# Time mix of an RWKV layer inside a three-layer block: another order of the small products, and y summed in PSUM

**Trace summary.** One profiled execution on the slowest core, in us unless ns is written; L12 is line 12 of the kernel. 1 busy time (PEld: TensorE's weight loads), 2 busy tenths in 40 slices (PEclk: granted clock), 3 DMA queues, 4 the chain that ended last, 5 costly groups with the idle time before them and its releaser, 6 DMA issues. The chain is left out here.

```text
span 2547.0 us, 32582 instructions
## 1 busy us (share of the span) xinstructions
PE 2224.2 (87%) x13786; PEld 1627.7 (64%) x13786; DVE 1172.0 (46%) x1828; ACT 899.3 (35%) x1398; POOL 165.3 (6%) x175
## 2 busy tenths in 40 slices
PE   8999999976999886799999989977897878888875
PEld 8777888855766775577888867766876333333331
DVE  4457565347465565576664341846545211111112
ACT  5344443237653222453443244644323111111111
POOL 0000000000001110000000000000420111101111
PEclk9899999988999887799999999975898899999988
DMA  5122222322210101122222323120114899999996
GB/s 204 67 78 88 85 97 90 96 87 91 83 67 13 20 15 51 58 100 83 99 88 87 107 83 124 66 67 14 30 40 188 353 419 418 409 407 401 405 411 235
DMA packets 107542, 377.27 MB, mean 148 GB/s; under 512 B 55008, under 2 KB 55792, under 8 KB 68736
## 3 DMA queue, kind: packets, MB, share of 16 engines
q1 hardware_dynamic: 85264, 294.34, 31.4%
q10 hardware_dynamic: 9744, 69.21, 6.5%
q0 software_dynamic: 12384, 11.58, 1.5%
HBM read 375.31 MB, written 27.53 MB: 158 GB/s over the span
## 5 line engine op out<-in xcount | busy, mean ns | idle before, releaser
L599 PE MATMUL ps<-xh,wh 128*128 128x512 f32 x1224 | 488.6, 399 | 61.4 <-DVE wl L563 41.5
L600 PE MATMUL ps<-xl,wh 128*128 128x512 f32 x1224 | 484.4, 396 | 0.0
L601 PE MATMUL ps<-xh,wl 128*128 128x512 f32 x1224 | 483.3, 395 | 0.0
L563 DVE TENSOR_TENSOR wl<-raw,wh 128x2048 fp32r<-128x2048 f32 (+2 forms) x123 | 255.1, 2074 | 280.3 <-ACT wh L557 280.3
L3626 PE MATMUL ps<-egu,XT 128*64 128x512 f32 x1088 | 273.8, 661 | 84.6 <-DMA egu<-e_up 79.0
L599 PEld LDWEIGHTS ps<-xh,wh 128*128 128x128 f32 x1224 | 234.6, 192 | 123.3 <-DVE wl L563 50.4
L601 PEld LDWEIGHTS ps<-xh,wl 128*128 128x128 f32 x1224 | 234.4, 191 | 50.3
L600 PEld LDWEIGHTS ps<-xl,wh 128*128 128x128 f32 x1224 | 235.1, 192 | 48.8 <-issue 0.2
L3626 PEld LDWEIGHTS ps<-egu,XT 128*64 128x64 f32 x1088 | 94.6, 151 | 240.3 <-issue 229.0
L557 ACT ACTIVATE wh<-raw 128x2048 fp32r<-128x2048 f32 (+2 forms) x123 | 212.7, 1730 | 90.4 <-PE ps L1082 69.2
L3644 DVE TENSOR_TENSOR HIDT<-ps,SIL 128x256 f32<-128x256 f32 x34 | 14.4, 425 | 351.7 <-ACT SIL L3636 351.7
(11 more groups left out here) (558 smaller groups left out, 3468.6 us busy)
## 6 DMA issues: line engine op xcount, KB each, us to landing
egu<-e_gate SPq DMA_DIRECT2D x68, 1024.0 KB, 14.1
egu<-e_up SPq DMA_DIRECT2D x68, 1024.0 KB, 24.9
ed<-e_down ACTq DMA_DIRECT2D x64, 1024.0 KB, 11.0
raw<-up SPq DMA_DIRECT2D x44, 1024.0 KB, 4.9
raw<-down SPq DMA_DIRECT2D x32, 704.0 KB, 4.1
raw<-rwkv_kr SPq DMA_DIRECT2D x8, 1024.0 KB, 4.8
raw<-in_dn SPq DMA_DIRECT2D x8, 1024.0 KB, 4.9
raw<-sgu_v SPq DMA_DIRECT2D x4, 1024.0 KB, 10.2
```

The lines of the kernel that those rows point to most:

```text
L563: e.tensor_tensor(K.WL[s][:, 0:n], K.RAW[r][:, 0:n], K.WH[s][:, 0:n].bitcast(F32), SUB).then_inc(*K.w_low.mark(i))
L599: e.matmul(o, h[:, q, k], x_high[:, k], start=k == 0, stop=False)
L600: e.matmul(o, h[:, q, k], x_low[:, k], start=False, stop=False)
L601: last = e.matmul(o, l[:, q, k], x_high[:, k], start=False, stop=k == KT - 1)
```

**Timings so far.**

- time, median of 3 (lowest to highest): 2534.87 us (2534.08 to 2547.94)
- profiled execution: its span: 2547.0 us
- PE, VectorE, ScalarE busy over the span: 2224.2, 1172.0, 899.3 us
- first to last product of the steps, in the trace: 841.6 to 1051.6 us
- granted TensorE clock from 945 to 985 us, and from 985 to 1000 us: 0.62, 1.00 of full speed

**Task.**

```python
def wkv7_scan(r, w, k, v, a, b):
    """S_t = S_{t-1} diag(w_t) + (S_{t-1} a_t) b_t^T + v_t k_t^T ; y_t = S_t r_t."""
    def step(state, inp):
        r_t, w_t, k_t, v_t, a_t, b_t = inp
        sa = jnp.einsum('bhvk,bhk->bhv', state, a_t)
        state = (state * w_t[:, :, None, :]
                 + sa[..., None] * b_t[:, :, None, :]
                 + v_t[..., None] * k_t[:, :, None, :])
        y_t = jnp.einsum('bhvk,bhk->bhv', state, r_t)
        return state, y_t
```

**Change tried.** In a step, the four products that RH needs go first, and those of y with the old state follow behind the signal to VectorE. The products of the new state are signalled before the y products with VU begin. Both parts of y are now summed in one bank of PSUM, and ScalarE copies the sum to AR, where VectorE had copied the first part to Y1 and added the second. The state's products move from bank 3 to bank 2. In the front two banks are taken at a time and the two heads of a pair alternate product by product; ScalarE and VectorE read the banks in that order. The products of AKV alternate between the two halves of the rows. Waits on the signal "s" for a quarter's last y become waits on "y" (left out below where nothing else changes).

```diff
...
@@ -1605,6 +1605,12 @@
     return K.sets[q % 3]
+def head_items(v):
+
+    hl = 2 * (v // 4) + v % 2
+    return slice(4 * hl, 4 * hl + 4), v // 2 % 2
+
+
 def turned_keys(K, q, c):
     return (K.B if c else K.KB)[:, 2 * q:2 * q + 2].rearrange("p a (b k) -> p (a b) k", k=256)
@@ -1672,17 +1678,20 @@
         v += 1
         return solve_bank(f"f{q}", v - 1)
-    for hl in range(4):
-        j, r = 2 * q + hl // 2, 64 * (hl % 2)
+    for jl in range(2):
         for c in range(2):
-            b = take()
+            bs = [take(), take()]
             own, across = slice(64 * c, 64 * c + 64), slice(64 - 64 * c, 128 - 64 * c)
             for n in range(4):
                 f = 128 * n + 64 * c
                 for left, p in ((K.KB, own), (K.B, across)):
-                    last = e.matmul(K.ps[p, b, 128 * n:128 * n + 128].rearrange("p (a j) -> p a j", a=2), left[r:r + 64, j, f:f + 64],
-                                    K.AR[r:r + 64, :, j, f:f + 64], start=True, stop=True)
-            last.then_inc(*K.solve_sum.mark(q, 2 * hl + c))
+                    for par in range(2):
+                        r = slice(64 * par, 64 * par + 64)
+                        last = e.matmul(K.ps[p, bs[par], 128 * n:128 * n + 128].rearrange("p (a j) -> p a j", a=2),
+                                        left[r, 2 * q + jl, f:f + 64], K.AR[r, :, 2 * q + jl, f:f + 64], start=True, stop=True)
+                        if n == 3 and left is K.B:
+                            last.then_inc(*K.solve_sum.mark(q, 4 * jl + 2 * c + par))
+            yield
             yield
     for c in range(2):
         for jl in range(2):
@@ -1700,8 +1709,8 @@
         b = take()
         for nl in range(2):
             n = 2 * half + nl
-            for h in (0, 64):
-                for hl in range(4):
+            for hl in range(4):
+                for h in (0, 64):
                     jl, par = hl // 2, hl % 2
                     f = 128 * (2 * q + jl) + 64 * par
                     c0 = 256 * nl + 128 * par + 64 * jl
@@ -1718,15 +1727,13 @@
     if q > 1:
         e.wait_ge(*K.diag_out(f"rw{q - 2}", 7))
         e.wait_ge(*K.pool_solve(q - 2, "masked", 1, 5))
-    for hl in range(4):
-        it = slice(4 * hl, 4 * hl + 4)
-        for c in range(2):
-            v = 2 * hl + c
-            across = slice(64 - 64 * c, 128 - 64 * c)
-            o = K.ps[:, solve_bank(s, v)].rearrange("p (n a j) -> p n a j", n=4, a=2)
-            e.wait_ge(*K.solve_sum(q, v))
-            e.activation(MT[across, it], o[across, :, 0], ACT.Copy).then_inc(*K.act_solve.mark(q, "m", v))
-            yield
+    for v in range(8):
+        it, c = head_items(v)
+        across = slice(64 - 64 * c, 128 - 64 * c)
+        o = K.ps[:, solve_bank(s, v)].rearrange("p (n a j) -> p n a j", n=4, a=2)
+        e.wait_ge(*K.solve_sum(q, v))
+        e.activation(MT[across, it], o[across, :, 0], ACT.Copy).then_inc(*K.act_solve.mark(q, "m", v))
+        yield
     yield
     e.wait_ge(*K.solve_sum(q, "kbt", 1, 1))
     for c in range(2):
@@ -1752,17 +1759,17 @@
     if q == 0:
         e.wait_ge(*K.turn_sum("vt", 7))
         e.wait_ge(*K.dve_scale(KT - 1, "bv"))
-    for hl in range(4):
-        it = slice(4 * hl, 4 * hl + 4)
-        for c in range(2):
-            v = 2 * hl + c
-            own = slice(64 * c, 64 * c + 64)
-            o = K.ps[:, solve_bank(s, v)].rearrange("p (n a j) -> p n a j", n=4, a=2)
-            e.wait_ge(*K.act_solve(q, "m", v))
-            e.tensor_tensor(K.ZZ[own, it], o[own, :, 0], K.mask("stru", 4)[own], MUL).then_inc(*K.dve_solve.mark(q, "zz", v))
-            e.tensor_tensor(RKB[:, it, c], o[:, :, 1], K.mask("incu", 4), MUL).then_inc(*K.dve_solve.mark(q, "rkb", v))
-            K.board.empty(("solve", SOLVE_AT[s] + v), K.dve_solve(q, "rkb", v))
-            yield
+    if q == 3:
+        e.wait_ge(*K.recur_sum(0, 7, "y"))
+    for v in range(8):
+        it, c = head_items(v)
+        own = slice(64 * c, 64 * c + 64)
+        o = K.ps[:, solve_bank(s, v)].rearrange("p (n a j) -> p n a j", n=4, a=2)
+        e.wait_ge(*K.act_solve(q, "m", v))
+        e.tensor_tensor(K.ZZ[own, it], o[own, :, 0], K.mask("stru", 4)[own], MUL).then_inc(*K.dve_solve.mark(q, "zz", v))
+        e.tensor_tensor(RKB[:, it, c], o[:, :, 1], K.mask("incu", 4), MUL).then_inc(*K.dve_solve.mark(q, "rkb", v))
+        K.board.empty(("solve", SOLVE_AT[s] + v), K.dve_solve(q, "rkb", v))
+        yield
     yield from nothing(4)
@@ -1889,13 +1896,18 @@
         P_ = slice(64 - 64 * c, 128 - 64 * c)
         f = 64 * ch
         e.wait_ge(*(K.dve_recur(q, "st", ch - 1) if ch else K.dve_recur(q, "zero")))
-        for par in range(2):
-            r = slice(64 * par, 64 * par + 64)
-            for jl in range(2):
-                j = 2 * q + jl
-                e.matmul(K.ps[P_, par, 64 * jl:64 * jl + 64], K.AR[r, 0, j, f:f + 64], K.ST[r, jl], start=True, stop=True)
-                last = e.matmul(K.ps[r, par, 256 + 64 * jl:256 + 64 * jl + 64], K.ST[r, jl], K.AR[r, 1, j, f:f + 64], start=True, stop=True)
+        for jl in range(2):
+            for par in range(2):
+                r = slice(64 * par, 64 * par + 64)
+                last = e.matmul(K.ps[P_, par, 64 * jl:64 * jl + 64], K.AR[r, 0, 2 * q + jl, f:f + 64], K.ST[r, jl], start=True, stop=True)
         last.then_inc(*K.recur_sum.mark(q, ch, "a"))
+        if ch:
+            e.wait_ge(*K.act_recur(q, "y", ch - 1))
+        for jl in range(2):
+            for par in range(2):
+                r = slice(64 * par, 64 * par + 64)
+                e.matmul(K.ps[r, 3, 64 * jl:64 * jl + 64], K.ST[r, jl], K.AR[r, 1, 2 * q + jl, f:f + 64], start=jl == 0, stop=False,
+                         skip_group_check=True)
         yield
         e.wait_ge(*K.dve_recur(q, "rh", ch))
         for par in range(2):
@@ -1907,19 +1919,19 @@
         yield
         e.wait_ge(*K.act_recur(q, "u", ch))
         e.wait_ge(*K.act_recur(q, "v", ch))
-        if ch:
-            e.wait_ge(*K.dve_recur(q, "y", ch - 1))
-        for par in range(2):
-            r = slice(64 * par, 64 * par + 64)
-            for jl in range(2):
-                e.matmul(K.ps[r, 3, 64 * jl:64 * jl + 64], turned_keys(K, q, c)[:, n, 128 * jl + 64 * par:128 * jl + 64 * par + 64],
-                         K.VU[:, c, par, jl], start=True, stop=True)
-        for par in range(2):
-            r = slice(64 * par, 64 * par + 64)
-            for jl in range(2):
+        for jl in range(2):
+            for par in range(2):
+                r = slice(64 * par, 64 * par + 64)
+                last = e.matmul(K.ps[r, 2, 256 + 64 * jl:320 + 64 * jl], turned_keys(K, q, c)[:, n, 128 * jl + 64 * par:128 * jl + 64 * par + 64],
+                                K.VU[:, c, par, jl], start=True, stop=True)
+        last.then_inc(*K.recur_sum.mark(q, ch, "s"))
+        for jl in range(2):
+            for par in range(2):
+                r = slice(64 * par, 64 * par + 64)
                 it = 4 * (2 * jl + par) + n
-                last = e.matmul(K.ps[r, 3, 128 + 64 * jl:192 + 64 * jl], K.VU[:, c, par, jl], z["RKB"][:, it, c], start=True, stop=True)
-        last.then_inc(*K.recur_sum.mark(q, ch, "s"))
+                last = e.matmul(K.ps[r, 3, 64 * jl:64 * jl + 64], K.VU[:, c, par, jl], z["RKB"][:, it, c], start=False, stop=jl == 1,
+                                skip_group_check=True)
+        last.then_inc(*K.recur_sum.mark(q, ch, "y"))
         yield
@@ -1929,9 +1941,9 @@
     def values(ch):
         p = slice(64 * (ch % 2), 64 * (ch % 2) + 64)
         if ch > 1:
-            e.wait_ge(*K.recur_sum(q, ch - 2, "s"))
+            e.wait_ge(*K.recur_sum(q, ch - 2, "y"))
         elif q:
-            e.wait_ge(*K.recur_sum(q - 1, 7, "s"))
+            e.wait_ge(*K.recur_sum(q - 1, 7, "y"))
         e.activation(K.VU[p, ch % 2], K.VT[p, ch // 2, 256 * q:256 * q + 256].rearrange("p (j a v) -> p a j v", j=2, a=2),
                      ACT.Copy).then_inc(*K.act_recur.mark(q, "v", ch))
@@ -1948,6 +1960,9 @@
         e.activation(K.VU[P_, c], K.ps[P_, 2, 0:256].rearrange("p (a j v) -> p a j v", a=2, j=2), ACT.Copy).then_inc(
             *K.act_recur.mark(q, "u", ch))
         yield
+        e.wait_ge(*K.recur_sum(q, ch, "y"))
+        e.activation(K.AR[:, 1, 2 * q:2 * q + 2, 64 * ch:64 * ch + 64], K.ps[:, 3, 0:128].rearrange("p (j v) -> p j v", j=2),
+                     ACT.Copy).then_inc(*K.act_recur.mark(q, "y", ch))
         yield
@@ -1963,21 +1978,14 @@
         e.wait_ge(*K.recur_sum(q, ch, "a"))
         e.tensor_tensor(K.RH[P_], K.ps[P_, 0:2, 0:128].rearrange("p a (j v) -> p a j v", j=2),
                         z["AKV"][P_, n].rearrange("p (a j v) -> p a j v", a=2, j=2), ADD).then_inc(*K.dve_recur.mark(q, "rh", ch))
-        if ch:
-            e.wait_ge(*K.dve_recur(q, "y", ch - 1))
-        for par in range(2):
-            e.tensor_copy(K.Y1[64 * par:64 * par + 64], K.ps[64 * par:64 * par + 64, par, 256:384].rearrange("p (j v) -> p j v", j=2)).then_inc(
```

(13 more changed lines are left out.)

**Forecast.** The prediction took most of a step as latency along one chain (PE, VectorE, PE, ScalarE, PE, VectorE). Savings of 13 (steps) + 7 (VectorE) + 6 (front) = 26 us gave 2509 us, range 2491 to 2530.

**Effect.** The edit hardly moved the run time (-0.41%).

The changed kernel took 2532.75 us (median of 15 runs, 2520.15 to 2539.40) beside 2542.22 us of the kernel before (15 runs, 2534.08 to 2549.58): a ratio of 0.9959, 95% interval 0.9947 to 0.9972, or about 10 us.

The account below looks back on a forecast made before the run.

Parts of the forecast that it names:

- What one step gains: In each step: signalling the state's products first saves 0.47 us, RH's earlier start 0.2 to 0.4; together 0.6 us.
- How many steps gain: Over the 32 steps: 19 us, but about a third lie beside the inverse's DRAM round trip, so 13 us remain.
- VectorE's relief: VectorE loses two copies and one sum per step; shortens each quarter's first two steps and those beside group normalisation: 7 us.
- The front: In the front, overlapping heads in different row halves save about 0.3 us in each of 32 banks, half counting: 6 us.
- ScalarE's y copy as a loss: In the steps, y products wait for ScalarE's copy, 1.5 us each: 2557 us; slower by over 1% given 0.06.

**Why the prediction was wrong.**

The forecast was 2509 us, 26 us less than the 2534.87 us measured for the kernel before at that time, in a range of 2491 to 2530. Measured were 2532.75 us beside 2542.22, about 10 us less; the kernel before took 7 us more over 15 runs than over its first 3, so the gain is what is judged here. The direction held; the size was two and a half times too large, because the gain of one step was carried to steps that latency does not set. In half of the 32 steps PE was busy for 93 to 97% of the time before, with products of other work between those of the step; in four more VectorE now waits for a bank of the front instead. (The front is the products inside a chunk of tokens, the back those that build the next quarter's inverse, RH the right-hand side that VectorE makes in each step. Products are counted as the trace records them, twice each.)

- **What one step gains: right.** The forecast saw that the state's sum waited for y products, and RH for products that it does not need, and put the two at 0.6 us a step, 0.47 and 0.2 to 0.4, with less at full clock. The two steps with no other work on PE went from 5.13 and 5.16 to 4.21 and 4.20 us at half clock: 0.47 from signalling the state's products first, as read off, and 0.49 from RH, more than counted. At full clock such a step gained 0.52 us.
- **How many steps gain: wrong, and the main miss.** It called most of every step a chain of latency and let only the steps beside the inverse's trip through DRAM out, two thirds of 32, for 13 us. But in the twelve steps that have the back in between, PE itself is full: 512 recorded products in 18.15 us, busy 94%, 35 ns each. Another order of the 160 of them that are the steps' own leaves their number as it was. These steps went from 18.65 to 18.15 us per quarter in two quarters, and from 21.08 to 22.14 in the third, where PE waited 2.1 us for the DRAM trip and so lost what earlier steps had won. The steps 2 and 3 of quarters 0 and 1 are as full (in quarter 0 before, PE busy for 6.99 of 7.33 and 8.69 of 8.96 us): with the steps alone changed they gained 0.01 to 0.28 us each, while the faster products of the front alone took those of quarter 1 from 16.3 to 12.9. With the back moved behind the steps in both kernels, the same twelve steps did fall by 10.8 us, most of them at half clock (at full clock a step fell by 0.52 us, from 4.18 to 3.66, so by estimate some 6 us is what twelve steps at full clock could give), and the two kernels were 18 us apart instead of 10 (2580.64 and 2562.52 us). That PE's stream, not VectorE's order, holds them was shown by letting RH pass the back's sums: RH came 1.1 us earlier in one of the four steps, and they took 18.01 us against 18.15.
- **VectorE's relief: too large, and wrong for two quarters.** 7 us were forecast for the steps in which VectorE works through rows and masks, and beside the normalisation. The steps 0 and 1 of quarters 0 to 2 fell by 1.2 us in all, from 54.3 to 53.1, and 1.1 of that is quarter 2, which has no front beside it. In quarters 0 and 1 VectorE is busy too, but its next mask waits for ScalarE's copy of a bank of the front; that wait, none and 0.4 us in steps 0 and 1 before, is now 1.03 and 0.95, in part just where the copies of y had stood. Work taken from an engine ahead of such a wait in its own order only made the wait longer. Beside the normalisation the forecast held in kind: the two steps that VectorE fills (busy for 6.86 of 7.05 us before, 6.07 of 6.20 after) fell by 0.85 and 0.83. That makes some 2.8 us in place of 7, if all of it is put down to the relief, which no run took apart from the new order.
- **The front: right, and about the size.** Heads in the two row halves do overlap: the products of two banks start within 1.70 us where those of one took 1.70, at half clock. The forecast gave 6 us; with the front alone changed the kernel took 0.9962 of the time before (0.9946 to 0.9977, about 10 us), and its trace shows 6.8 us, 2.4 ahead of the steps and 4.4 in them, most of it in steps 2 and 3 of quarters 0 and 1 (16.3 to 12.9 us in quarter 1).
- **ScalarE's y copy as a loss: did not come.** The forecast's way to the other side was that y products wait for ScalarE's copy of the last y. These products show 0.0 us of idle time before them.

So the measured 10 us have two parts. With the steps alone changed the kernel gained 0.29% (ratio 0.9971, 0.9958 to 0.9984; 7.5 us in the trace), with the front alone 0.38%. Of the 7.5 us, 4.2 came in quarter 3, 1.9 in quarter 2, and only 0.9 in the sixteen steps of quarters 0 and 1. The two parts together are more than the whole change, 0.67% beside 0.41%, a gap little larger than the intervals allow; in the traces it is 14.3 us beside 11.6. Part of that is in quarter 3: in the trace of the changed kernel its step 0 took 7.44 us, against 5.74 with the steps alone changed. The window's granted clock was 0.77 on average instead of 1.00, and the normalisation's first three products (recorded as six) took 4.5 us instead of 2.8. First the changed kernel, then the one with the steps alone changed. The upper line is the window (its us, busy us and records of PE, weight loads, VectorE, ScalarE and GpSimd, granted clock, share of DMA, GB/s), the lower one the group (busy us, mean ns, idle before):

```profile
986.69:994.13 7.44, 6.58 (x47) 3.47 (x48) 2.96 (x7) 1.96 (x5) 0.00 (x0) 0.77 0.93 351
...
L2023 PE MATMUL ps<-AR,cst 128*128 128x512 f32 x6 | 4.5, 922 | 0.0
```

```profile
984.70:990.44 5.74, 4.88 (x47) 2.88 (x48) 2.96 (x6) 1.96 (x5) 0.00 (x0) 1.00 0.92 333
...
L2024 PE MATMUL ps<-AR,cst 128*128 128x512 f32 x6 | 2.8, 610 | 0.0
```

Another trace of the changed steps and front, with only VectorE's sums shifted, had 5.74 us in that step, at a clock of 1.00, so where the clock falls varies from run to run or with small shifts; which of the two was not tried.

**What to carry to other kernels.**

Before a saving per step is multiplied by the number of steps, look at each kind of step for what fills it. Where PE was busy for 94% of the time, with short products of other work, the new order gained 0.03 to 0.36 us a step; where it waited for the chain, 0.5 to 1.0. Take work from an engine where that engine never waits (0.8 us a step here), not ahead of a place where it waits next. Products of two row halves, taken in turn into two banks, took no longer here than one half alone, and the front changed so was worth 0.38% of the kernel by itself.

**What the runs showed of the hardware.**

PE's granted clock went with the company of the steps: beside the back it was 1.00, and with the back apart the same four steps of quarter 0 had 0.64 (new) and 0.60 (old) on average, with PE busy for 12.26 of 16.05 and 13.56 of 19.62 us instead of 17.10 of 18.15. A step of 5.15 us at half clock and one of 4.18 at full clock, both of the old order, differ by a good fifth, though the second has a bank of the front beside it. So a saving read from an undisturbed step at the lower level (1.2 GHz), 0.9 us, has to be taken anew, 0.52 us, for steps that run at the upper one (2.4 GHz).

VectorE's small products took over five times as long while GpSimd multiplied its masks. The changed kernel's VectorE, with GpSimd's four masks from 838.27 for 4.94 us:

```profile
839.80 0.99 DVE L1788 TENSOR_TENSOR rw1PR<-rw1FB,rw1X 128x4 f32<-128x4 f32 x1
...
841.01 1.00 DVE L1788 TENSOR_TENSOR rw1PR<-rw1FB,rw1X 128x9 f32<-128x9 f32 x1
...
842.25 1.00 DVE L1788 TENSOR_TENSOR rw1PR<-rw1FB,rw1X 128x16 f32<-128x16 f32 x1
```

```profile
838.27 4.94 POOL L1665 TENSOR_TENSOR tmp<-MT,cst 128x512 f32<-128x512 f32 x4
```

The product of 128x25 behind them, when GpSimd was done, took 0.20 us, and the reductions between them 0.16 to 0.17. The same product of 128x16 took 0.18 us in quarter 2 of the kernel before, where GpSimd's masks had ended at 956.34:

```profile
951.40 4.94 POOL L1659 TENSOR_TENSOR tmp<-MT,cst 128x512 f32<-128x512 f32 x4
...
956.60 0.18 DVE L1781 TENSOR_TENSOR rw3PR<-rw3FB,rw3X 128x16 f32<-128x16 f32 x1
```

By estimate, three products at 1.00 us in place of some 0.18 are 2.5 us of VectorE's time in step 0, before and after the change alike. The Trainium skill's page "SBUF — State Buffer", section "Who interferes with whom", says that only the port pair shared by the two engines causes contention, as an exclusive lock; by that the trace agrees, with 1.00 us against 0.18. No run here moved the masks away.
